# Decay exponents built on TensorE from the masks and the decay rows, in place of broadcast loads and an addition on GpSimd

**Profiler page.** One profiled execution on the slowest core, in us unless ns is written; L12 is line 12 of the kernel. 1 busy time (PEld: TensorE's weight loads), 2 busy tenths in 40 slices (PEclk: granted clock), 3 DMA queues, 4 the chain that ended last, 5 costly groups with the idle time before them and its releaser, 6 DMA issues. The chain is left out here.

```text
span 1939.7 us, 24385 instructions
## 1 busy us (share of the span) xinstructions
PE 1832.2 (94%) x10148; PEld 1467.0 (76%) x10148; DVE 482.9 (25%) x995; ACT 389.5 (20%) x854; POOL 212.0 (11%) x234
## 2 busy tenths in 40 slices
PE   8997999999999998999639999999999999999996
PEld 5544555875545695555329999999999999999995
DVE  4371110652010373117750111111111111111014
ACT  3333231553121363222200000000000000000004
POOL 0070011130100032000000000111000111101010
PEclk9997999999999998999859999999999999999998
DMA  5110101112000321633316668677666868766785
GB/s 186 48 47 1 63 33 27 34 42 73 1 33 27 110 54 44 215 115 121 125 64 229 201 235 270 232 256 267 225 225 232 281 219 274 251 223 232 242 261 218
DMA packets 147852, 292.71 MB, mean 151 GB/s; under 512 B 7480, under 2 KB 32744, under 8 KB 147796
## 3 DMA queue, kind: packets, MB, share of 16 engines
q1 hardware_dynamic: 140932, 269.77, 39.8%
q0 software_dynamic: 6864, 22.17, 4.5%
HBM read 260.22 MB, written 31.70 MB: 150 GB/s over the span
## 5 line engine op out<-in xcount | busy, mean ns | idle before, releaser
L1660 PE MATMUL bank<-arena 128*128 128x164 f32 x4096 | 582.8, 303 | 0.6 <-DVE arena L1568 0.6
L1660 PEld LDWEIGHTS bank<-arena 128*128 128x128 f32 x4096 | 574.3, 191 | 1.2 <-DVE arena L1568 1.0
L1679 PE MATMUL bank<-arena 128*128 128x164 f32 x2048 | 295.3, 303 | 0.0
L1679 PEld LDWEIGHTS bank<-arena 128*128 128x128 f32 x2048 | 286.5, 190 | 0.0
L1063 PE MATMUL bank<-arena 128*128 128x512 f32 (+1 forms) x576 | 233.1, 567 | 5.5 <-ACT arena L633 5.5
L1063 PEld LDWEIGHTS bank<-arena 128*128 128x128 f32 x576 | 111.2, 194 | 125.6 <-issue 95.0
L1572 DVE TENSOR_TENSOR arena<-bank,arena 128x328 f32<-128x328 f32 x64 | 32.0, 499 | 586.8 <-ACT arena L1512 586.8
L1028 PE MATMUL bank<-arena 128*128 128x384 f32 x528 | 171.2, 485 | 0.0
L1357 PE MATMUL bank<-arena 128*128 128x512 f32 x352 | 159.5, 611 | 1.0 <-issue 0.7
L1028 PEld LDWEIGHTS bank<-arena 128*128 128x128 f32 x528 | 99.9, 189 | 70.9
L1512 ACT ACTIVATE arena<-bank 128x328 f32<-128x328 f32 x64 | 28.4, 443 | 570.1 <-PE bank L1660 570.1
(11 more groups left out here) (210 smaller groups left out, 1485.1 us busy)
## 6 DMA issues: line engine op xcount, KB each, us to landing
arena<-in_w_up SPq DMA_DIRECT2D x32, 2048.0 KB, 12.7
arena<-in_w_down SPq DMA_DIRECT2D x32, 2048.0 KB, 10.5
arena<-in_w_gate SPq DMA_DIRECT2D x32, 2048.0 KB, 8.1
arena<-in_w_in SPq DMA_DIRECT2D x8, 1536.0 KB, 6.4
arena<-in_x_sample SPq DMA_DIRECT2D x16, 512.0 KB, 6.7
arena<-decay_rows SPq DMA_DIRECT2D x22, 256.0 KB, 3.7
residual<-arena SPq DMA_DIRECT2D x11, 512.0 KB, 5.0
ffn_in<-arena SPq DMA_DIRECT2D x11, 512.0 KB, 3.6
```

Source lines behind the costliest of these rows:

```text
L1660: last = pe.matmul(ps[2 * w + fp % 2][:, a * SLOTS:(a + 1) * SLOTS], ring[2 * (fp // 2) + w][:, k, f * P:(f + 1) * P], xeT[:, k, :], start ...
L1679: last = pe.matmul(ps[4 + dp % 2][:, a * SLOTS:(a + 1) * SLOTS], ring[4 + dp // 2][:, k, dt * P:(dt + 1) * P], hidT[:, k, :], start=k == 0 ...
```

**Starting point.**

| what | value |
|---|---|
| median of 3 runs | 1942.48 us (1941.62 to 1946.16) |
| the profiled execution: time, span from first to last instruction | 1941.62 us, 1939.7 us |
| TensorE busy | 94% |
| VectorE, ScalarE, GpSimd busy | 25%, 20%, 11% |
| mean granted clock of TensorE | 0.971 |
| forward loop of the first pair, of the second pair | 350.40 to 421.66, 670.10 to 741.36 us |

**Task.**

```python
Dlog = b[..., :, None] - b[..., None, :] + li[..., None, :]
Dlog = jnp.where(mask, Dlog, -jnp.inf)
...
scores = jnp.einsum('bhntd,bhnsd->bhnts', qc, kc) * jnp.exp(Dlog - m_t[..., None])
num = (w_inter[..., None] * jnp.einsum('bhntd,bhnde->bhnte', qc, C_prev)
       + jnp.einsum('bhnts,bhnse->bhnte', scores, vc))
```

**Patch.** The exponents no longer come by DMA. TensorE writes them to PSUM bank 3: `decay_exponents` multiplies the identity (a new bf16 copy, `ident_b`) with the masks, which puts the mask of all four (direction, head) blocks in the bank, 512 columns; then for each block it adds a product of a column of the identity, repeated 128 times as the stationary operand (36 rows), with the tile's `negM` (36 rows, 128 columns), which puts the row of that head on all 128 partitions. ScalarE reads the bank in place of the ring. The semaphores of the bank, `full[3]` and `free[3]`, take the place of `decay_masked` and `decay_taken`. TensorE makes the exponents of tile 0 ahead of the loop, and those of tile i+1 inside tile i, between the state terms and the state products. `mask_decay`, `load_decay`, the DRAM tensor, its two stores, the ring and the waits for them on SyncE and GpSimd are gone. VectorE makes `ident_b` at the start of the program, behind a wait for the identity.

```diff
+        ident_b = sb("ident_b", [P, P], BF16)
...
                 for n in range(3, len(w_blocks)):
-                    if n == 6:
-                        multiplied(sp, block_last[4])
-                        sp.wait_ge(rows_out_d, 32)
-                        for i in range(NT):
-                            load_decay(i)
-                        sp.wait_ge(decay_taken, NT)
                     load_w(n)
-                    if n == 3:
-                        sp.wait_ge(rows_ready, 1)
-                        for d in range(2):
-                            sp.dma_start(neg_d[:, 2 - 2 * d:4 - 2 * d, :], negM[d * BW:d * BW + 4, :]).then_inc(rows_out_d, 16)
...
-                multiplied(sp, block_last[7])
-                for i in range(RING_E):
-                    load_decay(NT + i)
                 multiplied(sp, ("vo", 1, NT - 1, 0))
...
-                for i in range(RING_E, NT):
-                    load_decay(NT + i)
...
-                    for i in range(2):
-                        mask_decay(p, i)
                     for i in range(NT):
-                        if i + 2 < NT:
-                            mask_decay(p, i + 2)
...
                 def decays(p, i, n):
 
-                    act.wait_ge(decay_masked, n + 1)
+                    act.wait_ge(full[3], n + 1)
...
-                        last = act.activation(E[:, q * P:(q + 1) * P], decay[p][i % RING_E][:, q, :], ACT.Exp,
+                        last = act.activation(E[:, q * P:(q + 1) * P], ps[3][:, q * P:(q + 1) * P], ACT.Exp,
                                               bias=cols[:, i, 3, r:r + 1])
-                    last.then_inc(decay_taken, 1)
+                    last.then_inc(free[3], 1)
...
+                dve.wait_ge(ident_done, 1)
+                st.do(dve.tensor_copy(ident_b[:, :], ident[:, :]))
...
-                        dve.wait_ge(decay_taken, m + 1)
+                        dve.wait_ge(free[3], m + 1)
...
+                def decay_exponents(p, i, n):
+
+                    if n:
+                        pe.wait_ge(free[3], n)
+                    pe.matmul(ps[3][:, :], ident_b[:, :], masks[:, 1 if i == BT else 0, :, :].unsqueeze(2).to_broadcast([P, 2, 2, P]),
+                              start=True, stop=False)
+                    for q, (d, h) in enumerate(ORDER):
+                        r = row(d, 2 * p + h)
+                        last = pe.matmul(ps[3][:, q * P:(q + 1) * P], ident[0:NR, r:r + 1].to_broadcast([NR, P]),
+                                         negM[0:NR, tile_cols(i)], start=False, stop=q == 3)
+                    last.then_inc(full[3], 1)
...
+                    decay_exponents(p, 0, p * NT)
                     for i in range(NT):
...
                             last.then_inc(full[4 + half], 1)
+                        if i + 1 < NT:
+                            decay_exponents(p, i + 1, m + 1)
                         state_products(("cf0", p, i), ("cf1", p, i), p, i, n, 0)
```

More of the change, by code:

```diff
@@ L135, in encoder_program @@
     acc_d = nc.dram_tensor("residual", (T, D), F32, kind="Internal").ap()
-    neg_d = nc.dram_tensor("decay_rows", (2, 4, T), F32, kind="Internal").ap()
     ctx = ExitStack()
@@ L175, in encoder_program @@
         Cf = area("Cf", 3 * VW).rearrange("p (j d) -> p j d", j=3)
-        RING_E = 5
-        decay = [[area("W", 512, shift=((0, 3328)[p]) + s * 512).rearrange("p (q t) -> p q t", q=4) for s in range(RING_E)] for p in range(2)]
         Wb = [area("W", KT * PAIR, shift=s * KT * PAIR).rearrange("p (k n) -> p k n", k=KT) for s in range(2)]
@@ L239, in encoder_program @@
         silu_done = sem("silu_done")
-        rows_out_d, decay_masked, decay_taken = sem("rows_out_d"), sem("decay_masked"), sem("decay_taken")
-        decay_in = [sem(f"decay{s}_in") for s in range(RING_E)]
         og_ready = sem("og_ready")
@@ L374, in load_w @@
                     sp.dma_start(to, w_view[:, :, c:c + w]).then_inc(w_slot_in[n % 2], 16)
[L376 to L381, removed]
                 def load_x(i):
@@ L507, in _ @@
                     pool.tensor_tensor(dst, dst, U[j][:, body], ALU.subtract).then_inc(mixed_ready, 1)
[L509 to L514, removed]
                 for p in range(2):
```

**Estimate beforehand.** TensorE, busy without a gap in both loops, was taken as the bound; 0.89 + 0.21 = 1.10 us per tile over 22 tiles adds 24.2 us, removal 0, giving 1966.3 us, range 1961 to 1977.

**Outcome.** Change in run time: +1.6%.

The changed kernel takes 1975.63 us (median of 4 runs, 1974.06 to 1976.11) against 1942.38 before (median of 4 runs). The ratio on record, taken from the runs and not from the two medians, is 1.0165, 95% interval 1.0149 to 1.018. It is 33 us slower; the forecast was 24.

The account below looks back on a forecast made before the run.

Parts of the forecast that it names:

- TensorE bounds the loop, and it never waits for the decays: Forward loop over 11 tiles: TensorE busy all 71.26 us, 6.48 us per tile, with no wait for decay loads or additions.
- The removal is worth 0: Dropping two stores, 22 decay loads and 22 GpSimd additions of 1.09 us each was priced at 0 us.
- The four row products cost 0.89: Per tile on TensorE: four f32 products of 36 rows, 8 records of 0.111 us, 0.89 us.
- the row floor of 36 rows: Records with 16 moving columns cost 0.107 us each, so fewer rows do not go below the floor of 128 stationary columns.
- possible bubble: Each new group on TensorE might lag 0.23 us, as a weight load does at the 64-column pair; 5 us over 22 tiles.
- The mask product costs 0.21, the estimate by bytes: Per tile on TensorE: one bf16 record of 512 columns at one clock per 2-byte column, 0.21 us.
- The sign that was named: In a tile's trace, 0.21 us from the mask product to the first 36-row record, 0.111 between the rest.
- ScalarE, VectorE, the head of the loop and of the program cost nothing: Exponentials keep about 3 us of cover, VectorE's loop needs 5.5 of 7.58 us, both heads cost 0.
- Serial loads: Weight loads not overlapping the 36-row products: 1.95 us per tile, +43 us, 1985 us; chance 0.03.
- The clock falls: 36-row products in the loops drop TensorE's granted clock to 0.50, the run growing to 2100 us; chance 0.02.
- a dearer mask product: Mask product at one f32 record, 0.44 us per tile instead of 0.21; +29 us in the range's high end.
- the first rival: Mask product costs 0.44 or 0.88 us (+29 to +39 us, 1971 to 1981), or each new group has a bubble; chance 0.20.

**Why the prediction was right in direction and 9 us short.**

- *TensorE bounds the loop, and it never waits for the decays*: right. The loop is 100% busy before and after, and the run with nothing removed has the same period.
- *The removal is worth 0*: right, by the same run.
- *The four row products cost 0.89*: the step that failed. Their records are right (0.111 each in the middle of the group), but the term lacked the two changes of height around them. It measured 0.89 + 0.39 = 1.28 us per tile, 28.2 us in place of 19.6. The 8.6 us between are nearly all of the 9 that the forecast was short. I had looked at the row floor of 36 rows, all of one height, and at loads that overlap among products of equal shape. I saw the same effect in the trace of before, the 0.23 us behind which the load of the 64-column pair starts; I put it down as a possible bubble of 5 us for the high end, and did not ask what set it off. It comes at a change of shape (there of width, here of height), and the new group makes two of them for each tile. The trace of before has both sides of it: the load starts with its product going into the 64-column pair (387.05) and again coming out (387.53).

```profile
387.05 0.38 PE L1006 MATMUL bank<-arena 128*64 128x193 f32 x1
...
387.06 0.38 PE L1007 MATMUL bank<-arena 128*64 128x193 f32 x1
...
387.53 0.30 PEld L1009 LDWEIGHTS bank<-arena 128*128 128x128 f32 x2 [0.28 <-issue]
```

The two halves of the pair lie side by side, so the state products are six steps of 193 columns, which at 0.164 would take 0.98 us; they take 1.33. The visit to another width thus costs up to 0.35 us in the kernel before, near the 0.39 that the visit to another height costs in the new group, and this price was to be had before any run.

- *The mask product costs 0.21, the estimate by bytes*: the size is right, 0.216 alone and 0.215 when doubled. That the bytes are the reason is not shown. The sign that was named, 0.21 from the mask product to the first 36-row record, came out as 0.31, because the change of height lies there. The Trainium skill's figure for bf16 products of 512 columns, in "TensorE: Matmul & The Clock Gate", section "Wait — 56ns, not 53.3ns?", is 215.7 ns, and the trace agrees.
- *ScalarE, VectorE, the head of the loop and of the program cost nothing*: right. The table load did not even wait; in the first loop VectorE waited once for the exponentials, 1.9 us, and TensorE for nothing.
- *Serial loads (chance 0.03)*: the loads of equal height do overlap, among 36-row products too; only the first load behind each change of height does not. The Trainium skill, "TensorE: Matmul & The Clock Gate", section "The mechanism", has the rule that loads overlap products in flight only where the row groups differ. The trace does not agree: with equal heights the load ran 0.11 to 0.22 us ahead. The measurement decides.
- *The clock falls*: it did not, 1.00 in both loops with 36-row records in them.
- *Range and chances*: 1961 to 1977 holds 1975.6, near its high end, which had the bubble in it and a dearer mask product. The bubble was real and 1.7 times as large as priced (8.6 us against 5), the dearer product was not. So that the range holds is in part luck: with the right mask product and the bubble as priced its high end would have been 1942.5 + 24.2 + 5 = 1972. The forecast's own band, 1963 to 1969 with a chance of 0.70, was missed; what came true is half of the first rival (0.20), the bubble.

No version that was run reaches the kernel before: with full height the group still costs 1.11 us of a stream without a gap, and it replaces work that was hidden. Forms with fewer or cheaper records were not tried.

**What to carry to other kernels.**

Moving work from idle engines and queues to the engine that bounds the loop costs its whole price: 22 loads and 22 additions of 1.09 us were free, and 22 groups of 1.49 us were not. Price an added product by its records, and look in the trace for what a change of shape costs there; here it was about 0.2 us each way. Where a small product stands among full-height ones, try padding it with zero rows to their height (8.5 us by the periods here), or putting it where the shape changes already (4 us here). The mark of such a change in these traces is a weight load that starts with its product and not ahead of it, with idle time that nothing explains.

**What the runs showed of the hardware that was not expected.**

- A product of 36 rows among products of 128 costs 0.39 us more per visit than one of 128 rows (0.613 against 0.223); 100 rows cost what 128 cost. Inside a run of 36-row products there is no such cost: of the 1.08 us from the first of the eight records to what follows them, all but 0.19 are their 0.111 each.
- f32 and bf16 products can alternate without a cost: 0.216 us per tile for one bf16 product of 512 columns between f32 ones.
- ScalarE's exponentials are quicker from the bank than from `arena`: four of 128x128 take 1.14 us from first start to last end, 1.27 before, and one takes 368 ns in place of 395.
